# Writing out the first expert quad and moving its token scaling, PSUM banks, gate transposes and bias scatter

## The edit

In the routing, TensorE's matmuls for the earlier tiles' slot counts (`slots_before`) are given out ahead of the wait for the third tile's mask, and half of a gather moves behind `place(1)`. VectorE scales the first tokens (`xTe`) before `gates(1)` instead of after the count. The first pair's first gate_up writes banks 6 and 7 instead of 0 and 1. The last term of the count and the transposes of the gates (`wT`) move on TensorE from before the first gate_up to behind it. The bias scatter moves behind the second expert's gate_up, and its additions on VectorE behind the second copy of `pre`. The first quad is written out ahead of the loop on VectorE and ScalarE, as it was on TensorE, and the loading of the loop count moves behind it. On VectorE, the reduction of the count and what follows it stay where they were, ahead of the first pair.

```diff
@@ TensorE, routing
             logits_part(1, lg1, range(4, KD))
-            for f in range(2):
-                first_tokens(0, f)
-            place(1)
-            done(count(1, cnt), "cnt")
+            sl1 = slots_before(1)
+            first_tokens(0, 0)
+            place(1, sl1)
+            first_tokens(0, 1)
             for f in range(2):
                 first_tokens(1, f).then_inc(xt_full[f], 1)
-            pe.wait_ge(gate_ready, 3)
-            o = take("wT")
-            for s in range(3):
-                n, a = TILE_N[s], TILE_0[s]
-                mm = pe.transpose(o[0:EXPERTS, a:a + n], gate_all[0:n, s, 0:EXPERTS], ident[0:n, 0:n])
-                if s < 2:
-                    mm.then_inc(g_full[6 + s], 1)
-            done(mm, "wT")
+
+            def first_gates():
+
+                done(count(1, cnt), "cnt")
+                pe.wait_ge(gate_ready, 3)
+                o = take("wT")
+                for s in range(3):
+                    n, a = TILE_N[s], TILE_0[s]
+                    mm = pe.transpose(o[0:EXPERTS, a:a + n], gate_all[0:n, s, 0:EXPERTS], ident[0:n, 0:n])
+                done(mm, "wT")
...
@@ TensorE, gate_up
+                    if start and k % 4 == 0:
+                        pe.wait_ge(xg_done, k // 4 + 1)
...
-                        mm = halves(bank[PRE[q]], xTe[:, k, SLOTS * x:SLOTS * x + SLOTS],
+                        mm = halves(bank[(PRE_0 if start else PRE)[q]], xTe[:, k, SLOTS * x:SLOTS * x + SLOTS],
...
@@ TensorE, pair
                 gate_up(0, 2 * h, i, None if start else scatters, start)
-                for part in range(3 if start else 0):
-                    scatters(part)
+                if start:
+                    first_gates()
+                    for b in range(6):
+                        if b != 4:
+                            all_freed(b)
                 pe.wait_ge(pre_done[0], n * 2 + 1)
                 turn_pre(0)
                 pe.wait_ge(pre_done[1], n * 2 + 1)
                 turn_pre(1)
                 gate_up(1, 2 * h + 1, i)
+                if start:
+                    pe.wait_ge(gtr_done, 1)
+                    for part in range(3):
+                        scatters(part)
 
                 pe.wait_ge(acc_done, n * 5 + 5)
...
@@ VectorE, ahead of the pairs
             first_slots(1)
+            dve.wait_ge(s_n2p, 16)
+            for f in range(2):
+                dve.wait_ge(xt_full[f], 1)
+                step(TTo(xTe[:, 4 * f:4 * f + 4, :], p3(bank[f], 4, 128), last(n2p[:, 4 * f:4 * f + 4], 128), ALU.mult),
+                     xg_done)
             gates(1)
...
             o = full(dve, "cnt")
             free(V.reduce_max(cmax[:, 0:1], o[:, 0:EXPERTS], AX_X), "cnt")
...
             step(TS(nit[:, 0:1], cmax[:, 6:7], float(QUADS), None, ALU.mult), cnt_ready)
-            dve.wait_ge(s_n2p, 16)
-            for f in range(2):
-                dve.wait_ge(xt_full[f], 1)
-                step(TTo(xTe[:, 4 * f:4 * f + 4, :], p3(bank[f], 4, 128), last(n2p[:, 4 * f:4 * f + 4], 128), ALU.mult),
-                     xg_done)
             dve.wait_ge(s_late, 96)
             for s in range(3):
                 norm_rows(s)
...
-            its = dve.value_load(nit[0:1, 0:1], min_val=QUADS, max_val=QUADS * ROUNDS)
...
@@ VectorE, pair
-                for j in range(5):
+                selections()
+                for j in range(0 if start else 5):
                     scattered(n, j, SC[j], j + 1)
                 for x in range(2):
                     p, u = piece(2 * hh + x, GU - 1)
                     dve.wait_ge(e_free[p], q * USES + (u + 1))
-                    link(V.tensor_copy(pre[:, 1, :], bank[PRE[1]][:, :]), pre_done[1], n * 2 + (x + 1))
+                    b = (PRE_0 if start and x == 0 else PRE)[1]
+                    if start and x == 0:
+                        dve.wait_ge(yt_done, 1)
+                    link(V.tensor_copy(pre[:, 1, :], bank[b][:, :]), pre_done[1], n * 2 + (x + 1))
+                    for j in range(5 if start and x else 0):
+                        scattered(n, j, SC[j], j + 1)
...
-            with dve.Fori(0, its) as q:
+            for hh in range(2):
+                pair(0, hh, hh == 0)
+            its = dve.value_load(nit[0:1, 0:1], min_val=QUADS, max_val=QUADS * ROUNDS)
+            with dve.Fori(1, its) as q:
                 for hh in range(2):
                     pair(q, hh)
@@ ScalarE, pair
-                link(nc.scalar.copy(pre[:, 0, :], bank[PRE[0]][:, :]), pre_done[0], n * 2 + (x + 1))
+                b = (PRE_0 if start else PRE)[0]
+                link(nc.scalar.copy(pre[:, 0, :], bank[b][:, :]), pre_done[0], n * 2 + (x + 1))
...
                 take_pre(0, n, 2 * h, i, start)
+                if start:
+                    o = full(act, "wT")
+                    ins = nc.scalar.copy(GTs[0:EXPERTS, :], o[0:EXPERTS, 0:TOK])
+                    ins.then_inc(gtr_done, 1)
+                    act.wait_ge(gtr_done, 1)
```

More of the change, by code:

```diff
@@ L297, in build @@
         PRE, FMB, DN = (0, 1), (2, 3), (4, 5)
+        PRE_0 = (6, 7)
         SC, SC_END = [7, 6, 5, 4, 7], [7, 6, 5, 4, 0]
@@ L1078, in logits_part, with slots_before @@
                     done(mm, f"lg{s}")
-            def place(s):
+            def slots_before(s):
                 n = TILE_N[s]
@@ L1084, in place @@
                 o = take(f"sl{s}")
-                for r in range(0, 128, n):
[L1086 to L1090, removed]
+                pe.wait_ge(mask_ready, len(before))
+                for i, q in enumerate(before):
+                    pe.matmul(o[0:n, 0:EXPERTS], ones[0:TILE_N[q], 0:n], msk[0:TILE_N[q], q, :], start=(i == 0),
+                              stop=False)
+                return o
+            def place(s, o):
+                n = TILE_N[s]
+                pe.wait_ge(mask_ready, TILE_ORDER.index(s) + 1)
+                for r in range(0, 128, n):
+                    mm = pe.matmul(o[r:r + n, 0:EXPERTS], triu[0:n, 0:n], msk[0:n, s, :], start=(s == TILE_ORDER[0]),
+                                   stop=True)
                 done(mm, f"sl{s}")
@@ L1149, in _ @@
             wo_part(1, 0, o, range(4))
-            place(2)
+            place(2, take("sl2"))
             lg0 = take("lg0")
@@ L1154, in _ @@
             wo_part(1, 0, o, range(4, KD))
-            place(0)
+            place(0, slots_before(0))
             cnt = take("cnt")
@@ L1170, in _ @@
             logits_part(1, lg1, range(4, KD))
-            for f in range(2):
-                first_tokens(0, f)
-            place(1)
-            done(count(1, cnt), "cnt")
+            sl1 = slots_before(1)
+            first_tokens(0, 0)
+            place(1, sl1)
+            first_tokens(0, 1)
             for f in range(2):
                 first_tokens(1, f).then_inc(xt_full[f], 1)
-            pe.wait_ge(gate_ready, 3)
-            o = take("wT")
-            for s in range(3):
-                n, a = TILE_N[s], TILE_0[s]
-                mm = pe.transpose(o[0:EXPERTS, a:a + n], gate_all[0:n, s, 0:EXPERTS], ident[0:n, 0:n])
-                if s < 2:
-                    mm.then_inc(g_full[6 + s], 1)
-            done(mm, "wT")
-            assert len(seen) == len(psum_order())
+            def first_gates():
[6 more added lines that the diff above has]
+                done(mm, "wT")
+                assert len(seen) == len(psum_order())
             def turn_gates():
@@ L1235, in down_chunk, with all_freed @@
                 mm.then_inc(e_free[p], 1)
[L1238 to L1241, removed]
+            def all_freed(b):
+                pe.wait_ge(pfree[b], max(u for bb, u in PSUM_USE.values() if bb == b) + 1)
             def pair(i, h, start):
                 n = i * 2 + h
-                pe.wait_ge(gtr_done, n + 1)
-                pe.wait_ge(xg_done, n * 2 + 2)
+                if start:
+                    for b in PRE_0:
+                        all_freed(b)
+                else:
+                    pe.wait_ge(gtr_done, n + 1)
+                    pe.wait_ge(xg_done, n * 2 + 2)
                 def scatters(part):
@@ L1288, in _ @@
                 pair(0, h, h == 0)
+            pe.wait_ge(cnt_ready, 1)
+            its = pe.value_load(nit[0:1, 0:1], min_val=QUADS, max_val=QUADS * ROUNDS)
             with pe.Fori(1, its) as i:
@@ L1578, in emptied_piece, with take_pre @@
                 act.wait_ge(e_free[p], i * USES + (u + 1))
-            def take_pre(x, n, e, i):
+            def take_pre(x, n, e, i, start=False):
                 emptied_piece(e, i, GU - 1)
-                link(nc.scalar.copy(pre[:, 0, :], bank[PRE[0]][:, :]), pre_done[0], n * 2 + (x + 1))
+                b = (PRE_0 if start else PRE)[0]
+                link(nc.scalar.copy(pre[:, 0, :], bank[b][:, :]), pre_done[0], n * 2 + (x + 1))
             def sigmoid(x, n):
@@ L1598, in take_y, with pair @@
                         link(ins, yt_done, n * 2 + (x + 2))
[L1600 to L1605, removed]
```

(38 more changed lines are left out.)

## The computation

```python
logits = (x2d @ w_router).astype(jnp.float32) + b_router.astype(jnp.float32)
top_v, top_e = lax.top_k(logits, TOP_K)            # 4 of 32
gates = jax.nn.softmax(top_v, axis=-1)
...
gu = xblk @ w_gate_up[e] + b_gate_up[e]            # 1024 -> 2048
gate, up = gu[..., :D_FF], gu[..., D_FF:]
gate = jnp.minimum(gate, SWIGLU_LIMIT)
up = jnp.clip(up, -SWIGLU_LIMIT, SWIGLU_LIMIT)
hmid = (up + 1.0) * (gate * jax.nn.sigmoid(SWIGLU_ALPHA * gate))
return hmid @ w_down[e] + b_down[e]                # 1024 -> 1024
...
y = x2d + sum over the 4 chosen experts of gate * expert(x2d)
```

## Where the time went without the edit

| | |
|---|---|
| median of 3 runs | 1330.84 us (1330.16 to 1333.82) |
| span of the profiled execution | 1330.0 us |
| TensorE busy | 1274.0 us, 96% |
| VectorE busy | 434.8 us, 33% |
| ScalarE busy | 256.1 us, 19% |
| DMA of the span | 447.84 MB, mean 337 GB/s |
| share of the chain that ended last | PE 73%, DMA 23% |

### One profiled run, no edit

The page is one execution under the profiler, slowest core; times in us unless marked ns, Lnnn a source line. Parts: engine busy times, 40 slices in busy tenths (PEclk is TensorE's granted clock), DMA queues, the critical chain, the costliest instruction groups (busy, mean ns, idle before and its releaser), DMA issues.

```text
span 1330.0 us, 16413 instructions
## 1 busy us (share of the span) xinstructions
PE 1274.0 (96%) x6358; PEld 640.7 (48%) x6358; DVE 434.8 (33%) x813; ACT 256.1 (19%) x479; POOL 32.9 (2%) x76
## 2 busy tenths in 40 slices
PE   7999999999999999999999999999999999999997
PEld 6767687667563443434434344343424334343433
DVE  3546665571144231222312222132122223222223
ACT  3464442210130111101101110111101011111102
POOL 6000000000000000000000000000000000000000
PEclk9999999999999999999999999999999999999999
DMA  9632310339668999999999999999999999999994
GB/s 274 191 95 69 95 33 1 91 115 348 251 254 343 414 428 427 428 427 428 429 427 429 429 427 430 428 429 429 428 429 429 427 429 429 428 429 428 428 428 186
DMA packets 62034, 447.84 MB, mean 337 GB/s; under 512 B 7653, under 2 KB 30265, under 8 KB 37292
## 3 DMA queue, kind: packets, MB, share of 16 engines
q1 hardware_dynamic: 59980, 440.34, 80.6%
q0 software_dynamic: 2016, 6.99, 1.8%
HBM read 442.30 MB, written 5.02 MB: 336 GB/s over the span
## 4 chain that ended last, share of the span: by engine, by line
PE 73%; DMA 23%; ACT 1%; DVE 1%; issue 1%; SPq 0%; DVEq 0%; ACTq 0%
PE bank L689 35%; DMA ring<-in_w_gate_up_dram 23%; PE bank L627 15%; PE bank L1123 7%; PE bank L1198 2%; PE bank L1054 2%; PE bank L1223 2%; PE bank L703 1%; PE bank L912 1%; PE bank L924 1%; PE bank L920 1%; PE bank L642 1%; PE bank L1191 1%; PE bank L744 0%; PE bank L857 0%
## 5 line engine op out<-in xcount | busy, mean ns | idle before, releaser
L689 PE MATMUL bank<-ring,zgb 128*64 128x512 f32 x2560 | 574.0, 596 | 23.3 <-DMA ring<-in_w_gate_up_dram 22.3
L689 PEld LDWEIGHTS bank<-ring,zgb 128*64 128x64 f32 x2560 | 176.7, 137 | 386.7 <-issue 325.8
L2032 DVE TENSOR_TENSOR xbuf<-xbuf,bank 128x512 f32<-128x512 f32 x85 | 58.5, 688 | 377.6 <-PE bank L1198 305.3
L627 PE MATMUL bank<-hTb,ring 128*128 128x320 f32 x640 | 179.0, 437 | 1.3 <-DVE hTb L1653 0.8
L627 PEld LDWEIGHTS bank<-hTb,ring 128*128 128x128 f32 x640 | 121.1, 191 | 54.9 <-issue 7.4
L689 PE MATMUL bank<-ring,oABb 128*64 128x512 f32 x512 | 112.6, 592 | 0.0
L1583 ACT COPY zgb<-bank 128x512 f32<-128x512 f32 x32 | 18.8, 586 | 485.4 <-PE bank L689 485.4
L2061 DVE COPY zgb<-bank 128x512 f32<-128x512 f32 x32 | 22.1, 691 | 232.9 <-PE bank L689 232.7
L1123 PEld LDWEIGHTS bank<-oABb,h2b 128*128 128x128 f32 (+1 forms) x768 | 88.7, 196 | 13.0 <-issue 13.0
L1123 PE MATMUL bank<-oABb,h2b 128*128 128x128 f32 (+1 forms) x768 | 94.1, 284 | 0.0
L1593 ACT COPY hTb<-bank 64x512 f32<-64x512 f32 x64 | 37.1, 580 | 193.7 <-PE bank L689 192.7
(11 more groups left out here) (391 smaller groups left out, 839.4 us busy)
## 6 DMA issues: line engine op xcount, KB each, us to landing
ring<-in_w_gate_up_dram SPq DMA_DIRECT2D x128, 2048.0 KB, 30.7
ring<-in_w_down_dram SPq DMA_DIRECT2D x63, 2048.0 KB, 34.0
ring<-in_w_in_dram SPq DMA_DIRECT2D x22, 1024.0 KB, 6.1
ring<-in_w_o_dram SPq DMA_DIRECT2D x4, 1024.0 KB, 14.4
ring<-in_w_up_b_dram SPq DMA_DIRECT2D x2, 1024.0 KB, 4.9
ring<-in_w_up_a_dram SPq DMA_DIRECT2D x2, 1024.0 KB, 5.1
out_dram<-ring POOLq DMA_DIRECT2D x1, 2048.0 KB, 11.4
ring<-in_w_down_dram SPq DMA_DIRECT2D x2, 1024.0 KB, 5.8
```

The source lines that it names most:

```text
L627: mm = pe.matmul(o[0:m, 0:TOK], w[:, k, c0:c0 + m], rhs[:, k, :], start=(k == 0), stop=(k == kk - 1))
L689: mm = pe.matmul(o[64 * f:64 * f + 64, 0:width], lhs, w[f] if isinstance(w, list) else w[:, width * f:width * f + width], start=start, sto ...
L2032: link(TTo(v, v, bank[b][:, :], ALU.add), acc_done, n * 5 + i)
```

## A guess before measuring

The stream of expert weights, 428 GB/s once saturated, was taken as the bound, so the first down chunk's delay counts in full: 1330.8 + 7.9 = 1338.7 us. Predicted: 1338.5 us, between 1334.5 and 1341.0.

## On the chip

The edit cost 0.76% of the run time.

The changed kernel takes 1342.38 us (median of 4 runs, 1339.02 to 1343.62) against 1330.91 us (4 runs) before. The ratio is 1.0076, 95% interval 1.0063 to 1.0089: slower by 10.1 us, between 8.4 and 11.8 (the medians themselves are 11.5 us apart). The direction was forecast; the time lies 1.4 us above the forecast range of 1334.5 to 1341.0. The profiled execution has a span of 1337.3 us (its run took 1339.02 us, the fastest of the four). Three executions took 1679, 2670 and 4637 us where all others of their kernels lie within a few microseconds of each other (one with the wait filled with 17 matmuls, one in the last experiment, one of the kernel before); they are left out of all medians and ratios.

A forecast was written before the change was run, and what follows sets the result against it.

The forecast's parts named there:

- this cost: VectorE reads the late count before 9.1 us of work once hidden under the first gate_up; second gate_up 2.3 us later.
- the delay counts in full: At the first down chunk: about 8 us later, the end moves equally, the saturated weight stream gives nothing back.
- The chain on VectorE: Between the two gate_ups: count and preparation take 9.1 us, from about 411.3 to 420.4; second gate_up starts about 421.9.
- The scatter behind the second gate_up: After the second gate_up's end at 435.8 us: scatter adds 4.7 us, the last addition 0.9 us.
- The step that failed: Second gate_up on TensorE: starts at about 421.9 us and ends at 435.8, with no term for the clock.
- That gain: First gate_up: with the scaling earlier, starts at about 397.0 us instead of 398.54.

The follow-up runs named there:

- the last experiment: The version with the first pair's down matmuls ahead of the gather, with bias scatter and banks put back as before the change: 1333.0 us, ratio 1.0012.

## Afterwards

### Why the kernel became slower, and why the forecast fell short

**The main cause.** TensorE computes the last term of the count of tokens for each expert, VectorE reads the count. The change moved that term behind the first gate_up (14 us of matmuls) but left VectorE's read ahead of its preparation of the first pair. VectorE's program runs in order, so it idled 13.3 us and did 8.5 us of work afterwards (0.9 us for the count, 7.6 us of preparation), and TensorE waited 8.0 us for VectorE's copy. The forecast named this cost, and this cause was the right one. With that one matmul put back the kernel took 1331.5 us instead of 1342.4 (before: 1330.9); with the matmul left late and VectorE's read put behind the preparation, 1330.9 us. The changed scatter, banks and written-out quad stayed in both, so none of them is the cost.

**That the delay counts in full: right.** The forecast held that the end moves by as much as the first down chunk, since that frees the next piece for a stream of weights that never catches up. In eight traces (before, the changed kernel twice, and five variants with the old order of the down matmuls) that chunk starts between 440.4 and 455.4 us, and the span ends 888.7 to 889.6 us after it in every one. That it is the stream and not TensorE that sets this distance shows in the traces before and after: the stream runs at 427 to 429 GB/s from 480 to 1290 us without a gap, while TensorE is busy for only 93.6 to 96.4% of the time between 800 and 1200 us. In the three traces with the first pair's down matmuls brought forward, to between 431.8 and 435.1 us, the distance is 893.2 to 895.0: there that chunk no longer sets the end.

**The chain on VectorE: right.** It was put at 9.1 us (the terms given for it make 9.0) and measured 8.5, the copy's start at 420.4 and measured 419.0, the second gate_up's at 421.9 (2.4 us after the 419.5 of before, where the forecast says 2.3) and measured 420.8 in one trace and 422.7 in the other.

**The scatter behind the second gate_up: right.** Its 4.7 us and 0.9 us for the last addition came out as 4.7 and 0.9.

**The step that failed: the sum left out the clock.** The forecast took the second gate_up at the 13.95 us of before. But behind TensorE's standstill of 8 us the clock was at half: the granted clock fell to 0.65 and 0.83 (in the second trace 0.85 and 0.64) in the two stretches of 10 us around the wait, and the second gate_up took 15.2 and 16.2 us. With unused matmuls in the wait, and nothing else altered, the clock stayed at 1.00, the gate_up took 13.95 us and the kernel 1338.0 us, against 1341.6 us beside it without them. So the forecast of 1338.5 us was about the time of this kernel at full clock. The omitted term is 1.2 and 2.3 us in the second gate_up, 0.4 us in the transposes ahead of it, and 2.4 to 3.7 us by the runs. The rest of what the slower runs have over the fastest was seen in one trace only: a further spell at half clock, at 394 to 396 us, with which the first gate_up started 1.9 us later. What brings it about is open.

The fastest run, 1339.02 us, lies inside the forecast range, and in its trace the first down chunk starts at 448.54 us, as the forecast has it (about 448.4). That is luck: the clock's 1.6 us were made up by a first gate_up that started 0.9 us earlier than forecast and a chain on VectorE that was 0.6 us shorter.

A second and smaller mistake was to take the moments of a single trace as fixed. The first gate_up starts between 396.0 and 398.6 us in five traces of kernels that are alike ahead of it. The gain of its earlier start is therefore read better from the moment when the third tile's choice is known: before, it started 5.3 us after, in the changed kernel 3.6 us after. That gain, 1.7 us, was put at 1.5. In the changed kernel's second trace it is only 0.2 us (5.0 us after), with the half clock just named in between.

**Where the gain went that the change does hold.** Once the count is mended, the kernel is no faster than before (1331.5 and 1330.9 us), though its stream of weights runs without the hole at 420 us (429 GB/s at 420 to 430 us, 339 before), since the second expert's pieces come free earlier. The stream then ran ahead into full buffers and nearly stood still at 442 to 447 us, until the first down chunk freed the next piece: 33 to 229 GB/s there, 272 from 440 to 450. With both down matmuls of the first pair brought ahead of the gather that hole closes and the kernel takes 1327.7 us, a ratio of 0.9973 (0.9962 to 0.9984) to before. With the scatter and the banks put back as before the change, the same version takes 1333.0 us, no less than the kernel before. So neither the moved scatter (with its banks) nor the early down matmuls gain anything alone; together they do, and the moved scatter with its banks is then worth 4.2 to 5.2 us. Of this about 1 us is the banks' part by the trace, the first gate_up's wait for both scaled halves (1.06 us); no run separates them.

### What to carry to other kernels

When a producer's step is moved later, look at every consumer: not whether it needs the value soon, but what stands behind its wait on the same in-order engine. Here one small reduction held back 7.6 us of work that needed nothing of it. In a kernel that ends on a saturated stream, find the release that the stream waits for last and put a price only on what moves that release; a gain ahead of it is lost again at the next late release, so the two must be moved together. A standstill of TensorE can cost more than its own length: here 8 us of it brought 1.6 to 2.7 us more, at half clock behind it.

### What the runs showed of the hardware

- A wait of 8.0 us on TensorE was followed by matmuls at the half clock: the same 64 matmuls took 13.95 us without the wait, 15.18 and 16.22 us behind it. In the first of these traces the clock was at 0.50 from 414 to 423 us, while TensorE waited from 411.8 to 419.75. The loss differs from run to run of one kernel.
- The granted clock also fell, to 0.83 at 390 to 400 us, in three traces with TensorE busy for 9.7 of the 10 us.
- A float32 matmul with 512 columns is recorded as two instructions and takes 0.86 us at full clock; 17 of them lasted 14.8 us.
- Weights that stream at 428 GB/s from 460 us to the end gave back less than 1 us of a delay of the first down chunk of 6 to 15 us, in five traces.
